# Three moves in a two-layer decoder step: products on cleared rows and an earlier input tile, an earlier weight copy, later key and value stores

## The diff under test

Four edits. VectorE clears `hsq`, and TensorE multiplies the cleared rows five times into the bank of the gate columns before these. The first tile of `ev_in_a` is multiplied before the sum of squares. `weights_high` of the second down tile is called in the last step of the gate and up loop instead of the first step of the down loop. The stores of keys and values are issued after the last transposed attention matrix of the layer 1 heads.

```diff
--- before.py
+++ after.py
@@ -183,8 +183,9 @@
 
 
     order.append(("ab",))
+    lin("ev_in_a", 1, 2, 2048)
     order.append(("ss", "mix", 0))
-    lin("ev_in_a", 4, 2, 2048)
+    lin("ev_in_a", 4, 2, 2048, 1)
     lin("ev_in_a", 8, 2, 2048, 4, lambda m: order.append(("hn", "l2", m - 4)))
     order.append(("gc",))
     lin("ev_in_a", 12, 2, 2048, 8, lambda m: order.append(("hn", "l2", m - 4)))
@@ -416,6 +417,7 @@
         (con_in, vec_in, x_in, pages_in, hist_in, memx_in, sgs_in, shs_in, fh_in, s5_in, bias_in) = [
             sem(n) for n in ("con_in", "vec_in", "x_in", "pages_in", "hist_in", "memx_in", "sgs_in", "shs_in",
                              "fh_in", "s5_in", "bias_in")]
+        idle_rows = sem("idle_rows")
         act_step, dve_step, pool_step = sem("act_step"), sem("dve_step"), sem("pool_step")
         msq_ready, pages_used = sem("msq_ready"), sem("pages_used")
         sq_ready, r_ready, h_ready = sem("sq_ready"), sem("r_ready"), sem("h_ready")
@@ -819,8 +821,9 @@
             pool.dma_start(s5bt, A["s5bt"]).then_inc(s5_in, 16)
 
             pool.wait_ge(hn_done, hn_no[("moba", 7)] + 1)
+            drained(pool, ("lin", "od_in", 11))
+            full(pool, ("PT", "moba", H - 1))
             store(A["o_k"], zo[:, 4:8, :], kv_stored)
-            drained(pool, ("lin", "od_in", 11))
             store(A["o_v"], zo[:, 8:12, :], kv_stored)
             for i in range(NT // 2):
                 pool.wait_ge(s5_g, 4 * (i + 1))
@@ -1247,9 +1250,8 @@
                 if l == 0:
                     copy_out(("bx",), bxs, bank(("bx",))[0:8, 0:512])
                 for i in range(FT + 2):
-                    if 1 <= i < FT:
+                    if 1 <= i <= FT:
                         weights_high(l, i + 1)
-                    if 1 <= i <= FT:
                         n = l * FT + i - 1
                         act.wait_ge(fconv_done, n + 1)
                         if i >= 3:
@@ -1259,7 +1261,7 @@
                         drained(act, ("lin", f"gu{l}", 2 * (i - 2) + 1))
                         f(act_hi[:, i - 2, :], act_[:, i - 2, :], ACT.Copy).then_inc(ah_ready, 1)
                 for m in range(KC):
-                    if m < KC - 1:
+                    if 0 < m < KC - 1:
                         weights_high(l, FT + m + 1)
                     if l == 0 and m:
                         squares("down0", (m - 1,))
@@ -1587,11 +1589,15 @@
                 return b, ins
 
             b = begin(("ab",))
+            pe.wait_ge(idle_rows, 1)
+            for _ in range(5):
+                mm(b[:, 0:T], hsq[:, 0, 0:128], hsq[:, 1, :])
             pe.wait_ge(vec_in, 16)
             for k in range(KC):
                 hready(0)(k)
                 ins = mm(b[0:40, 0:T], cols("w_ab", 40, 40 * k), h[:, k, :], k == 0, k == KC - 1)
             end(ins)
+            lin("ev_in_a", 0, KC, 2, h, T)
             pe.wait_ge(con_in, 16)
             norm(0)
             def gate_columns():
@@ -1617,7 +1623,8 @@
                 end(ins)
 
             for m in range(16):
-                lin("ev_in_a", m, KC, 2, h, T)
+                if m:
+                    lin("ev_in_a", m, KC, 2, h, T)
                 if 4 <= m < 12:
                     hn("l2", m - 4, T, bd)
                 if m == 7:
@@ -2258,6 +2265,7 @@
                     for i in pair:
                         after(i)
 
+            V.memset(hsq[:, :, :], 0.0).then_inc(idle_rows, 1)
             V.memset(epst[:, :], EPS).then_inc(eps_ready, 1)
             dve.wait_ge(vec_in, 16)
             dve.wait_ge(x_in, 16)
```

## What the kernel has to compute

```python
# each layer
h = rmsnorm(x, norm_mix[l])
x = x + mixer(h)                    # layer 0: gated delta rule and HGRN2; layer 1: block-sparse attention (MoBA) and S5
x = x + mem_attend(rmsnorm(x, norm_mem[l]), ...)
gt, up = split(rmsnorm(x, norm_ffn[l]) @ w_gu)      # 1024 -> 2 x 2816
gt = causal_dwconv(gt)
x = x + (silu(gt + conv_b) * up) @ w_down           # 2816 -> 1024
# layer 0 mixer
z = h @ ev_w_in      # q, k, v, zg: 16 tiles of 128 columns; beta and decay columns ("gate columns"): 16
# layer 1 mixer
q, k, v, u = split(h @ od_w_in)     # k and v rows are outputs too
# the 8 sample rows attend to 64 pages of cached keys and of cached values
```

## Baseline

| quantity | value |
|---|---|
| median of three runs | 1048.42 us |
| profiled execution: its time, its span | 1047.55 us, 1045.7 us |
| mean granted TensorE clock | 0.964 |
| busy: TensorE, VectorE, ScalarE, GpSimd | 95%, 68%, 41%, 10% |
| chain that ended last, TensorE's share | 74% |
| first weight tile of the ring, issued | 2.61 us |
| layer 1, first product of down tile 0, start | 970.37 us |
| layer 1, product act = silu * up of the last gate tile on VectorE, end | 973.94 us |
| TensorE waits for VectorE's low weight part, 420 to 520 us (layer 0) | 1.4 us, once |
| TensorE waits for key pages, in all | 3.5 us, 5 times |
| TensorE waits for value pages, in all | 6.5 us, 2 times (640 to 700 us) |
| stores `o_k`, `o_v`: issued, time to landing | 596.81 and 599.56 us; 6.3 and 6.6 us |

### Its profile

The page is one execution under the profiler, slowest core; times in us unless marked ns, Lnnn a source line. Parts: engine busy times, 40 slices in busy tenths (PEclk is TensorE's granted clock), DMA queues, the critical chain, the costliest instruction groups (busy, mean ns, idle before and its releaser), DMA issues.

```text
span 1045.7 us, 21028 instructions
## 1 busy us (share of the span) xinstructions
PE 989.4 (95%) x8388; PEld 879.3 (84%) x8388; DVE 714.9 (68%) x1530; ACT 429.5 (41%) x815; POOL 105.0 (10%) x205
## 2 busy tenths in 40 slices
PE   7997999889999999999999987798999999999996
PEld 5876988768897999999998774467899799999996
DVE  5875648763865798986657676596275579898642
ACT  3443226623664544444422113522276453434320
POOL 0010011211010021211000000001000002121100
PEclk9998999968999999999999997989999999999999
DMA  8331023522494455465546788974944555556531
GB/s 343 130 128 42 4 86 127 197 82 86 151 390 185 169 168 196 166 218 184 178 147 249 255 311 289 325 216 169 377 159 149 189 183 176 185 179 209 210 113 42
DMA packets 41571, 192.46 MB, mean 184 GB/s; under 512 B 4602, under 2 KB 5754, under 8 KB 24578
## 3 DMA queue, kind: packets, MB, share of 16 engines
q1 hardware_dynamic: 35858, 165.30, 45.3%
q0 software_dynamic: 4576, 24.25, 6.0%
q10 hardware_dynamic: 1040, 1.57, 0.4%
HBM read 183.75 MB, written 7.35 MB: 183 GB/s over the span
## 4 chain that ended last, share of the span: by engine, by line
PE 74%; issue 10%; DVE 7%; SPq 3%; DMA 3%; ACT 2%; POOL 0%; DVEq 0%; ACTq 0%; POOLq 0%
PE bank L1384 72%; DVE work L2138 3%; SPq L692 2%; PE bank L1387 1%; DVE work L2141 1%; DMA ring<-in_pool_v 1%; DMA ring<-in_pool_k 1%; SPq L665 1%; ACT work_r L856 1%; DVE ring_r L2138 1%; DMA x<-in_x 1%; DVE work L3041 1%; ACT work L856 0%; DVE ch L2423 0%; DVE sq L2138 0%
## 5 line engine op out<-in xcount | busy, mean ns | idle before, releaser
L1384 PE MATMUL bank<-h_r,ring_r 128*128 128x264 f32 (+1 forms) x896 | 237.7, 286 | 0.2 <-DVE ring_r L2138 0.2
L856 ACT ACTIVATE work_r<-ring 128x2048 fp32r<-128x2048 f32 (+1 forms) x60 | 125.0, 2087 | 191.7 <-PE bank L1384 191.7
L1384 PE MATMUL bank<-h_r,work_r 128*128 128x264 f32 x704 | 200.7, 285 | 0.0
L1384 PE MATMUL bank<-sq_r,work_r 128*128 128x264 f32 x704 | 199.9, 284 | 0.0
L2138 DVE TENSOR_TENSOR ring_r<-ring,work_r 128x2048 fp32r<-128x2048 f32 (+1 forms) x60 | 150.1, 2505 | 48.1 <-ACT work_r L856 48.1
L1384 PE MATMUL bank<-h,ring 128*128 128x264 f32 x720 | 170.5, 394 | 1.4 <-DMA ring<-in_od_in 1.4
L1384 PEld LDWEIGHTS bank<-h_r,ring_r 128*128 128x128 f32 x896 | 162.6, 188 | 0.9 <-issue 0.6
L1384 PEld LDWEIGHTS bank<-h,ring 128*128 128x128 f32 x720 | 137.8, 193 | 28.0 <-issue 4.2
L1384 PE MATMUL bank<-work_r,ring_r 128*128 128x264 f32 (+1 forms) x480 | 135.8, 283 | 0.0
L1384 PEld LDWEIGHTS bank<-h_r,work_r 128*128 128x128 f32 x704 | 132.2, 188 | 1.1 <-issue 0.9
L1384 PEld LDWEIGHTS bank<-sq_r,work_r 128*128 128x128 f32 x704 | 132.5, 188 | 0.1
(11 more groups left out here) (285 smaller groups left out, 1350.3 us busy)
## 6 DMA issues: line engine op xcount, KB each, us to landing
ring<-in_gu SPq DMA_DIRECT2D x44, 1024.0 KB, 4.9
ring<-in_down SPq DMA_DIRECT2D x16, 1408.0 KB, 6.1
ring<-in_pool_k SPq DMA_DIRECT2D x64, 256.0 KB, 3.8
ring<-in_pool_v SPq DMA_DIRECT2D x64, 256.0 KB, 4.1
ring<-in_ev_in_a SPq DMA_DIRECT2D x8, 1024.0 KB, 6.8
ring<-in_ev_in_b SPq DMA_DIRECT2D x8, 1024.0 KB, 4.9
work<-in_cv POOLq DMA_DIRECT2D x8, 1024.0 KB, 15.6
ring<-in_od_in SPq DMA_DIRECT2D x8, 1024.0 KB, 5.0
```

Source lines behind the costliest of these rows:

```text
L856: return nc.scalar.activation(out, in_, func, **k)
L1384: return nc.tensor.matmul(out, lhsT, rhs, start=start, stop=stop, skip_group_check=True)
```

## Forecast, written ahead of the run

TensorE was taken as the bound, its chain of waits unbroken from 12.48 to 85.36 us. Start, down and stores summed as 1048.4 - 1.4 - 2.9 - 0.4 = 1043.7 us, range 1041.5 to 1046.5.

## Measured

New time over old: 0.9955, so close to no change.

Twenty runs of each: the kernel after took 1040.42 us (1036.83 to 1045.86), the kernel before 1044.88 us (1041.17 to 1049.76). The ratio is 0.9955, 95% interval 0.9938 to 0.9973: faster by 4.7 us of 1044.88, between 2.8 and 6.5 us.

What follows compares the result with a forecast made beforehand.

Steps and rivals of the forecast that it cites:

- The down part: Second down tile, both layers: ScalarE's copy moves into an idle gap, removing TensorE waits of 1.45 and 1.4 us; minus 2.9 us.
- The start: Kernel start: gate products end near 10.2 us, first weight tile limits at 11.05, second tile starts at 15.1; minus 1.4 us.
- VectorE's later root: After the input tiles: VectorE gets the root about 2 us later, but TensorE's head-norm products trail by about 5 us; no delay.
- The stores: Layer 1 pages: stores leave the key pages' stretch (3.5 us of TensorE waits) for the value pages'; minus 0.4 us, a guess.
- The forecast's way to the slower side: Value pages: two stores over 6 us each delay them about 6 us, eating the gains; 1049.7 us; chance of slower 0.04.
- the first number of the sum: Whole kernel before the change: 1048.4 us, the level from which the forecast gains were subtracted.

## Afterwards

### Why the prediction was right in its sum of gains and wrong in its time

**The main cause.** The kernel became faster by 0.45% mainly because TensorE no longer waits at the second down tile of each layer: the ScalarE copy that makes this tile's high weight part is now called ahead of the last silu. With that one call moved alone the kernel took 0.9970 of the time before (0.9951 to 0.9989), about 3.1 us, and the two stretches around these tiles gained 1.56 and 1.53 us. In every trace with the call moved they gained 2.9 to 3.1 us together; in none without it did they gain anything.

**The down part**, the earlier copy, was forecast at 2.9 us: the ScalarE copy would move into an idle gap ahead of the silu, the low part would be ready at 977.0 us and TensorE's need came at 978.7 us. The traces show 2.9 us with the whole change (1.33 and 1.55). The low part was ready 1.1 us ahead of the need in layer 1, where 1.7 us were forecast. What the forecast had not seen is how near a second limit lies. VectorE's low part now starts together with two GpSimd subtractions that TensorE needs at the end of the first down tile. They took 4.31 us instead of 1.47, and in layer 0 ended at 485.10 us, where TensorE took 0.41 us from one group of products to the next instead of 0.12:

```profile
484.74 0.28 PE L1386 MATMUL bank<-work_r,ring_r 128*128 128x264 f32 x1
485.15 0.51 PE L1386 MATMUL bank<-work_r 128*128 128x264 f32 x2
```

That is a new wait of 0.3 us in this trace; in its layer 1, and in both layers with the copy moved alone, it was 0.05 us.

**The start**, five products on cleared rows and the first input tile ahead of the sum of squares, was forecast at 1.4 us (its own figures, 16.6 less 15.1, give 1.5): gate products at full pace end near 10.2 us, the first weight tile lands at 11.05 (11.01 by its rows) and is the limit, the second tile starts at 15.1. With the whole change the gate products ended at 10.16 and the second tile started at 14.67 instead of 16.56 us, 1.9 us sooner, because the weight tile landed at 10.5. The landing varies: in the four traces with this start the gain at that point was 1.13 to 1.89 us. The order of events was as forecast, and the limit was the one named. With the start alone, however, the timed ratio was 0.9998 (0.9980 to 1.0016), so its 1 to 2 us are shown at 16 us in the traces and not in the time. The reordering without the products on cleared rows gave 0.94 us at the same point in one trace, of which about 0.5 us was a full pace that came sooner by itself.

**VectorE's later root.** The new order gives VectorE the norm's root later, and this was said not to delay TensorE. It did not: TensorE had no wait from the second input tile to 84 us, with the whole change and with the start alone. The whole change's trace still lost 0.9 us of its 1.9 between there and 467 us, and the start alone gained 1.25 us in the same stretch. The clock shows why: from 60 to 84 us it was 0.86 in the first, 1.00 in the second and 0.93 in the kernel before, and the two leads moved by 1.68 us down and up there.

**The stores** of new keys and values, issued some 75 us later, were guessed at a gain of 0.4 us. Moved alone they measured 1.0008 (0.9988 to 1.0029), and the waits for pages and input tiles summed to 11.9 us against 11.4 before. A gain is not shown. The forecast's way to the slower side, two stores of 6 us each that delay the value pages by about 6 us, did not happen: alone, waits for value pages were 3.7 us, against 6.5 before.

**The step that failed** is the first number of the sum, 1048.4 us, the level of the kernel before. It is the median of three runs and was taken for the kernel's level. Twenty runs of the same kernel lie between 1041.17 and 1049.76 us with a median of 1044.88, and the three are among its seven slowest. The forecast change, -4.7 us, meets the measured -4.5 us of the medians; taken from 1044.88 the sum would have been 1040.2, against 1040.42 measured. That the sum of gains fits so closely is in part luck: the measured gain is known to 1.9 us either way, the start's term was 0.5 us short of its trace, and the stores' 0.4 us are not shown. The range had a lower end of 1041.5, only 2.2 us under the forecast, and no room for the level of the base, which lay 3.5 us off.

**What makes runs of one kernel differ** is in good part TensorE's granted clock. Of 29 runs of the kernel before, the ten fastest (1040.97 to 1044.22 us) had a mean granted clock of 0.969 and the ten slowest (1046.71 to 1049.19 us) 0.963. In the traces the place is the layer 1 mixer: seven of them agree to a few hundredths of a microsecond from 755 to 975 us and differ by 6.3 us from 506 to 755 us, where TensorE waits 8 to 16 us for pages and input tiles and the granted clock between 600 and 760 us was 0.88 to 0.95. The time in products there, less half of what ran at the lower clock level, is 213.1 to 213.6 us in all seven; the rest is waits, 19 to 25 us. The single pair of traces, 8.5 us apart, owes 4.75 us to this stretch, and no part of the change explains it: the two kernels with the highest gain there have the stores in different places, and a third with the down copy moved lost 1.55 us. Why the clock falls more often in one execution than in another is not shown, nor whether an edit has a share in it: with start and down copy changed, twelve runs had a mean granted clock of 0.961 against 0.966 of the runs of before beside them.

**What stays open**: how the 1.6 us beyond the down part divide between start and stores. A least-squares fit of three separate effects to the six ratios gives, as an estimate, 2.6 us for the down copy, 0.7 for the start and 0.8 for the stores, each uncertain by about 1.5 us. The traces favour the start. The times do not: putting the stores back where they were took the ratio from 0.9955 to 0.9979 (0.9957 to 1.0000), 2.5 us, while later stores alone gained nothing. The intervals overlap, so chance, a lower clock, or stores that help only together with the other parts all remain possible.

### What to carry to other kernels

Before a change is forecast as an absolute time, ask how far runs of the kernel before spread: three runs gave a level 3.5 us off, where the change was worth 4.5. An in-order engine that prepares the next tile's weights should do so as soon as the buffer is free, ahead of small work that still waits for its input: moving one call past one silu took away two waits of 1.4 us. Ask too what the moved work will now run beside. Compare the n-th instruction of the bounding engine over several traces: a stretch that repeats to 0.03 us can be read from one pair, a stretch that varies by 6 us cannot.

### What the runs showed of the hardware

**GpSimd and VectorE block each other.** Ahead of the change GpSimd's two subtractions ran alone (the kernel before; start us, length us of the two):

```profile
973.84 1.47 POOL L806 TENSOR_TENSOR work_r<-work,work_r 128x264 fp32r<-128x264 f32 x2 [1.96 <-ACT work_r L856]
```

With the change they start 0.03 us ahead of VectorE's subtraction with both inputs in SBUF, and take 4.31 us, while VectorE takes 3.67 instead of 3.09 us. The longer of the two took 3.60 us (shortest, median and longest in ns, with the down copy alone moved):

```profile
L806 POOL TENSOR_TENSOR work_r<-work,work_r x3: 757/804/3597, 963.4 to 966.9; 128x264 fp32r<-128x264 f32 x3
```

This fits one waiting for the other in turn: 0.58 us for VectorE behind the first, then most of VectorE's 3.09 us for the second. The Trainium skill's page "SBUF — State Buffer", section "Who interferes with whom", says that a VectorE instruction with two SBUF inputs and a GpSimd instruction that reads SBUF contend for a shared read port, and calls this sharing an exclusive lock. The trace agrees: VectorE takes 0.58 us longer, somewhat less than the 0.76 us of the first subtraction, and the second subtraction ends 0.6 us after VectorE (970.49 and 971.10 us). Which of the two held the port at each moment is not in the trace.

**TensorE's pace at the start.** In the kernel after, instructions of 264 columns took 0.48 us each in the mean from 1.48 us on, and 0.225 us each from 14.67 us on; a ratio of about two, these are the levels of 1.2 and 2.4 GHz. TensorE had been idle before 1.48 us. Without the products on cleared rows the sixteen gate products took 6.33, 5.69 and 5.08 us in three traces in which they started at 5.79, 5.90 and 6.96 us. The last, with the down copy alone:

```profile
6.96 5.08 PE L1383 MATMUL bank<-h,vec 128*40 128x264 f32 x16 [6.96 <-DVE h L2179]
```

The instructions were at full pace from 11.3, 10.1 and 9.9 us on in them: the moment of the rise moves from run to run. In the four traces with products on cleared rows they were so from 5.0 to 6.9 us on. The Trainium skill's page "TensorE: Matmul & The Clock Gate", Part 1, says that the half rate is the default and that activity releases it, at a point that varies by half a microsecond either way from run to run. These traces agree; the three moments above lie 1.4 us apart, somewhat more than the page gives. The products on cleared rows are such activity, at no cost seen here, since TensorE had nothing else to do.
